# A decoder trunk on 8 cores: the transposes of the normalised input run two tiles behind the output projection instead of three

## The diff under test

The lag of `"m"` becomes 2. Transposes of tile t-2 follow the matmuls of tile t, from tile 2 on, and ScalarE's evictions follow the same lag. Tiles 6 and 7 remain for the head: tile 6 between the halves of block 0 and block 1, tile 7 behind both halves of block 1. With three tiles the last one reused the first one's PSUM bank and waited for its eviction; with two each has its own bank.

```diff
-LAG = {"m": 3, "f": 2}
+LAG = {"m": 2, "f": 2}
...
                 at.append(take(1))
-                spare = [at[1][0] + 1, at[1][1] + 1, at[1][0] + 1]
-                transposes(s, "f", late[0], spare[0])
+                transposes(s, "f", late[0], at[1][0] + 1)
                 block_ready(s, "up1")
                 half(at[1], 1, 0, 0)
-                transposes(s, "f", late[1], spare[1])
                 half(at[1], 1, 1, 0)
-                ht_ready(s, "f", late[0])
-                transposes(s, "f", late[2], spare[2])
+                transposes(s, "f", late[1], at[1][1] + 1)
                 ht_ready(s, "f", 7)
```

## What the kernel has to compute

```python
for l in range(DEPTH):                      # 2 layers
    h = rmsnorm(x, norm_mix_pre[l])
    proj = h @ w_in[l]                      # retention, short conv, conformer conv, gates
    ...
    merged = gates[:, :, 0] * y_ret + gates[:, :, 1] * y_sc + gates[:, :, 2] * y_cf
    x = x + rmsnorm(merged @ w_o[l], norm_mix_post[l])
    h = rmsnorm(x, norm_ffn_pre[l])
    up = causal_dwconv(h @ w_up[l], ffn_conv_w[l])
    gate, val = jnp.split(up, 2, axis=-1)
    f = (jax.nn.silu(gate) * val) @ w_down[l]
    x = x + rmsnorm(f, norm_ffn_post[l])
```

## Baseline

| | |
|---|---|
| time, median of 3 runs | 2314.87 us (2314.08 to 2315.22) |
| the profiled execution's own time | 2315.01 us |
| its span on the slowest core (spans of all: 2301.3 to 2313.5 us) | 2313.5 us |
| TensorE busy | 2201.7 us, 95% |
| VectorE, ScalarE, GpSimd busy | 56%, 36%, 24% |
| granted TensorE clock, mean of the core | 0.994 |
| share of TensorE in the chain that ended last | 83% |
| TensorE waiting for `HN` ahead of the transposes, whole run | 52.1 us in 10 waits, the longest 42.3 us |

### Profiler output for the unedited kernel

How to read it: one execution, slowest core, us unless ns; L and a number is a source line. 1 busy time by engine, 2 the same in 40 slices (tenths; PEclk the granted TensorE clock), 3 DMA queues, 4 the chain that set the end, 5 groups by cost and what they waited for, 6 DMA issues and landing times.

```text
span 2313.5 us, 33078 instructions; the slowest of 8 cores (2301.3 to 2313.5 us)
## 1 busy us (share of the span) xinstructions
PE 2201.7 (95%) x11608; PEld 1017.5 (44%) x11608; DVE 1296.0 (56%) x1980; ACT 843.2 (36%) x1289; POOL 551.6 (24%) x649
## 2 busy tenths in 40 slices
PE   1999999999999999999989999999999999999998
PEld 0444444444444444444434444444444444444443
DVE  1653447774564545777355354577736634467752
ACT  2153225443235323544213532354422452244431
POOL 1111004443211101444210110244421111044420
PEclk9999999999999999999999999999999999999999
DMA  7334444862135343674233534277513253337611
GB/s 188 74 68 88 80 78 88 142 115 48 37 75 103 72 76 71 119 132 91 97 114 75 108 62 82 55 136 127 94 19 73 67 106 70 73 64 145 106 33 55
DMA packets 53506, 202.75 MB, mean 88 GB/s; under 512 B 8544, under 2 KB 8544, under 8 KB 46176
## 3 DMA queue, kind: packets, MB, share of 16 engines
q0 software_dynamic: 31680, 153.11, 36.7%
q1 hardware_dynamic: 21664, 47.53, 6.8%
HBM read 328.07 MB, written 8.39 MB: 145 GB/s over the span
## 4 chain that ended last, share of the span: by engine, by line
PE 83%; DVE 7%; issue 3%; ACT 3%; DMA 2%; POOL 1%; SPq 0%; DVEq 0%; ACTq 0%; POOLq 0%
PE PS L646 24%; PE PS L597 14%; PE PS L695 13%; PE PS L517 7%; PE PS L609 7%; PE PS L401 4%; PE PS L625 4%; PE PS L551 3%; DMA X<-x 1%; ACT arena L770 1%; PE PS L420 1%; PE PS L426 1%; DVE RS L977 1%; PE PS L566 1%; PE PS L381 1%
## 5 line engine op out<-in xcount | busy, mean ns | idle before, releaser
L646 PE MATMUL PS<-HT,RING 128*128 128x512 bf16 x2816 | 614.4, 380 | 12.4 <-ACT HT L741 5.1
L646 PEld LDWEIGHTS PS<-HT,RING 128*128 128x128 bf16 x2816 | 275.3, 98 | 344.9 <-issue 19.4
L597 PE MATMUL PS<-HT,RING 128*128 128x512 bf16 x1536 | 362.9, 379 | 0.0
L695 PE MATMUL PS<-arena 128*128 128x512 bf16 x1408 | 307.0, 379 | 0.0
L847 ACT ACTIVATE arena<-PS,PVt 128x1024 f32<-128x1024 f32 x176 | 195.8, 1114 | 301.8 <-PE PS L646 301.8
L1124 DVE SCALAR_TENSOR_TENSOR arena<-PS,PVt,arena 128x1023 f32<-128x1023 f32 x176 | 225.7, 1283 | 122.4 <-ACT FH L849 70.9
L1275 POOL TENSOR_TENSOR arena<-arena 128x1024 bf16<-128x1024 f32 x88 | 207.3, 2356 | 355.9 <-DVE arena L1132 180.6
L1088 DVE SCALAR_TENSOR_TENSOR arena<-arena,PS 128x512 f32<-128x512 f32 x192 | 131.9, 687 | 254.9 <-PE PS L609 237.8
L1200 POOL DMA_DIRECT2D RING<-wst x176 | 99.6, 570 | 672.5 <-PE PS L609 462.8
L837 ACT ACTIVATE arena<-PS 128x512 f32<-128x512 f32 x192 | 113.7, 597 | 357.1 <-PE PS L597 347.3
L1127 DVE SCALAR_TENSOR_TENSOR arena<-PS,PVt,arena 128x1022 f32<-128x1022 f32 x176 | 225.5, 1281 | 19.4 <-DVE arena L1124 1.4
(11 more groups left out here) (100 smaller groups left out, 2131.0 us busy)
## 6 DMA issues: line engine op xcount, KB each, us to landing
RING<-wst POOLq DMA_DIRECT2D x104, 512.0 KB, 6.7
RING<-wst POOLq DMA_DIRECT2D x32, 1152.0 KB, 9.3
RING<-wst POOLq DMA_DIRECT2D x24, 1024.0 KB, 8.6
arena<-wst POOLq DMA_DIRECT2D x44, 512.0 KB, 8.2
arena<-arena SPq DMA_DIRECT2D x256, 65.8 KB, 2.0
RING<-wst POOLq DMA_DIRECT2D x16, 768.0 KB, 14.4
X<-x SPq DMA_DIRECT2D x16, 512.0 KB, 5.1
out<-X SPq DMA_DIRECT2D x16, 512.0 KB, 2.6
```

The lines of the kernel that those rows point to most:

```text
L597: t = pe.e.matmul(PS[:, b, :], lhsT=Wg[:, kc, br * 128:(br + 1) * 128], rhs=HT[:, kc, sl], start=kc == 0, stop=kc == 7)
L646: u = pe.e.matmul(PS[:, at[gv] + pt, :], lhsT=W[:, kc, gv * 128:(gv + 1) * 128], rhs=HT[:, kc, pt * 512:(pt + 1) * 512], start=kc == 0, st ...
L695: y = pe.e.matmul(PS[:, b + h, :], lhsT=ACTT[:, kc, t * 128:(t + 1) * 128], rhs=WD[:, kc, h * 512:(h + 1) * 512], start=kc == 0, stop=kc = ...
```

## On the chip

New time over old: 1.019, so slower.

The changed kernel took 2359.65 us (median; undisturbed runs 2354.38 to 2362.26), the kernel before 2314.87 us on the same chip: ratio 1.019, 95% interval 1.0177 to 1.0202, some 44 us slower. (All ratios are of undisturbed runs, since in some runs one die or both ran slower whatever the kernel.) The profiled execution itself took 2362.26 us, with spans of 2345.0 to 2360.7 us by core; core 4 is the slowest, as before.

A forecast was written before the change was run, and what follows sets the result against it. TensorE, 95% busy, bounds the kernel; per stage 2.7 + 3 x 1.6 - 0.2, about 7.3 us (7.0 without gaps), over four stages 27 to 29 us, giving 2342 us, range 2334 to 2349.

The forecast's parts named there:

- The direction and the mechanism: Output projection: transposes asked for one tile sooner wait for the normalised tile; slower, chance 0.93, by 27 to 29 us.
- nothing behind absorbs them: Behind the waits in each stage: no time is regained, since the up projection starts from the last eviction.
- the head's new order: Up projection's head: its 0.18 us wait goes, counted as 0.2 us less per stage.
- The wait for the last eviction: End of the stage: the 1.26 us for the eviction of tile 7 stays.
- the length of the chain: VectorE's gain, addition and normalisation: needs 5.4 to 6.0 us, while two tiles behind leaves 3.45 or 3.9 us.
- the waits of tiles 2, 4 and 6: Each second tile meets the chain anew: 5.4 + 0.15 - 3.9 = 1.6 us each, three per stage.
- tile 0's part: Tile 0's transposes, asked for at 917.08, wait until about 919.75: 2.7 us per stage.

## Afterwards

### Why the prediction was wrong

**The direction and the mechanism were right.** The main cause of the 44 us is that TensorE, which sets the pace, now stands still for the normalised tile: on the slowest core of the profiled run some 36.5 us are these waits and 9.6 us a lower clock behind some of them. Tile t-2's normalisation stands behind tile t-1's gain and addition in VectorE's order, so it ends about 6.0 us after tile t-1's last matmul, while the next tile's matmuls, with transposes between, give it 3.45 to 3.9 us. The trace shows such waits in each of the four passes, 2.5 us for tile 0 and mostly 2.1 for tiles 2, 4 and 6, with the tiles between waiting little or nothing, as forecast. With TensorE fed extra matmuls inside those waits, the kernel still was 35 us slower than before: that is the waits' price by itself.

**That nothing behind absorbs them was right.** With tile 0 alone asked for early, its one wait of 2.5 us made the stage (from the first projection matmul to the first matmul behind the last eviction) 2.64 us longer, with nothing regained. That the head's new order costs nothing of its own was right too: with the head alone rearranged, which asks only for tile 5 sooner, the kernel was 5 us slower, by one wait of 1.6 us in each of three stages and 2.25 us in the fourth. The wait for the last eviction stayed at 1.26 us.

**The first step that failed is the length of the chain.** The forecast read 5.4 to 6.0 us, the difference being a wait of 0.60 us of VectorE for GpSimd, and put 5.4 into the waits of tiles 2, 4 and 6, 1.6 us each. It gave no reason for leaving the 0.60 us out there. In the kernel before, VectorE waits for GpSimd only at tile 0; from there to the head it is busy without a gap, and the root of the next tile starts with the addition and ends under it:

```profile
924.56 1.28 DVE L904 SCALAR_TENSOR_TENSOR X<-arena,NRM,X 128x1024 f32<-128x1024 f32 x1
924.58 0.57 POOL L1214 TENSOR_TENSOR NRM<-NRM,HALF 128x1 f32<-128x1 f32 x1
```

In the changed kernel each wait of TensorE delays the next matmuls, VectorE runs dry (1.86 us idle ahead of tile 3's gain), and each even tile begins as the first one did, the 0.60 us included. The chain is 6.0 us every time, and the waits of tiles 2, 4 and 6 are 2.1 us. With VectorE not waiting for the root of X (it scaled by the root that the addition had used, so the values are others) the kernel was 26 us slower instead of 44, each wait was some 0.68 us shorter, and the stages took 11.5 us less in all. Of this the forecast held tile 0's part and missed that of the other three tiles, about 7 us (an estimate: 3 x 0.6 us in four stages). That the forecast's 27 to 29 us comes near this kernel's 26 is chance, since that kernel has no gap at tile 0 either.

The gap comes from GpSimd's root, which there starts 0.13 us behind VectorE's addition and takes 1.58 us. On core 4 of the changed kernel 49 roots start during an addition: the 39 that start 0.12 us or more behind its start end 0.42 to 0.43 us behind its end, whatever their length (1.28 to 1.58 us), and the ten that start within 0.02 us take 0.57 us. The 64 that start during a gain, one of whose two inputs lies in PSUM, take 0.57 or 0.58 us. The Trainium skill, "SBUF — State Buffer", section "Who interferes with whom", says that a VectorE instruction with two inputs in SBUF, as this addition has, and a GpSimd operation that reads SBUF exclude each other, and the later one blocks until the first ends. The 39 and the 64 agree with that; the ten do so only if the root came first, which GpSimd's rough spans do not show; and no run here moved the root away from the addition, so this cause of the 1.58 us is likely and not shown.

**The second step that failed is a term that the sum did not have: TensorE's clock.** The forecast priced an idle microsecond as a microsecond. Behind some of the waits of 2.1 to 2.5 us the granted clock fell to 1.2 GHz, and 16 matmuls took up to 5.30 us instead of 3.62. On the slowest core that made 9.6 us in six stretches, on the others 3 us and more. With the waits filled by matmuls no such stretch was left in these stages; with the waits at 1.8 us or less, in the kernel without the second root, there was none either. So shortening the wait paid twice: that kernel was some 18 us faster than the changed one, 11.5 us by the chain, and the rest fits the clock.

In sum, on the slowest core: 36.5 us from the waits, of which the forecast held some 29, and 9.6 us from the clock, of which it held nothing. The waits alone, added to the time before, give 2351 us, already above the forecast's range of 2334 to 2349.

### What to carry to other kernels

When work is asked for earlier, compare the time that is given with the whole chain that makes it, and take the chain from a place where the engines start from idle, as they will after a wait; rows in which an engine runs without a gap do not show what its suppliers need then. A wait of the engine that sets the pace can cost more than its length, because its clock may fall behind it: look at the granted clock in the stretch behind the wait, and price a wait with and without it.

### What the runs showed of the hardware

- TensorE's granted clock fell to the lower level behind 25 of the 32 waits of 2.5 us for tile 0, and behind 19 of 32 where tile 0 alone was asked for early; behind five of eight waits of 2.25 us with the head alone rearranged; behind one of eight of 2.46 us and four of 72 of 2.11 us; and behind none of 1.8 us or less in the same stages. So the length of the wait alone does not decide, and what else does stays open. The same wait in the same place brought a slow stretch on one core and none on another, which fits the spread of the changed kernel's time (2354 to 2362 us).
- Extra matmuls inside a wait cost nothing and gave 7 to 10 us back on the slowest core, with the clock.
- A GpSimd root of one column took 0.57 us; where it started 0.12 us or more into a VectorE addition with both inputs in SBUF, it ended 0.43 us behind the addition's end, after up to 1.58 us.
